# A seventh PSUM bank and reordered score matmuls in the mLSTM mixing, head norms ahead of the convolution's taps, gates' tanh in one piece

**Profile.** How to read it: one execution, slowest core, us unless ns; L and a number is a source line. 1 busy time by engine, 2 the same in 40 slices (tenths; PEclk the granted TensorE clock), 3 DMA queues, 4 the chain that set the end, 5 groups by cost and what they waited for, 6 DMA issues and landing times.

```text
span 2133.1 us, 29631 instructions
## 1 busy us (share of the span) xinstructions
PE 1982.6 (93%) x12343; PEld 1619.2 (76%) x12343; DVE 972.2 (46%) x1661; ACT 815.9 (38%) x1412; POOL 117.0 (5%) x221
## 2 busy tenths in 40 slices
PE   4999999999999788999999999999999995889898
PEld 2777799987776456878888887867999985678766
DVE  1315411132222575254444324544765469555564
ACT  1324322233222143144333213554654353555464
POOL 5210000000101110000000000000000000000000
PEclk7999999999999888999999999999999998889999
DMA  7665444444553111313333322222566643235311
GB/s 244 206 209 152 139 156 151 149 126 132 157 159 108 40 40 40 98 51 99 95 93 96 97 84 75 74 71 80 156 181 176 205 137 100 60 80 131 100 40 40
DMA packets 360357, 246.69 MB, mean 116 GB/s; under 512 B 28199, under 2 KB 344085, under 8 KB 360224
## 3 DMA queue, kind: packets, MB, share of 16 engines
q1 hardware_dynamic: 342288, 186.51, 30.4%
q0 software_dynamic: 17616, 58.09, 8.8%
q10 hardware_dynamic: 320, 0.20, 0.0%
HBM read 239.50 MB, written 5.24 MB: 115 GB/s over the span
## 4 chain that ended last, share of the span: by engine, by line
PE 82%; DVE 10%; ACT 5%; issue 2%; DMA 2%; POOL 0%; ACTq 0%; DVEq 0%; POOLq 0%
PE bank L430 19%; PE bank L432 18%; PE bank L431 18%; PE bank L493 3%; PE bank L494 3%; PE bank L495 3%; PE bank L613 2%; PE bank L1224 2%; DVE t L1942 2%; DVE t L392 1%; PE bank L1104 1%; DMA t<-in_ada_w 1%; ACT t L766 1%; DVE t L1997 1%; PE bank L1332 1%
## 5 line engine op out<-in xcount | busy, mean ns | idle before, releaser
L430 PE MATMUL bank<-t,t 128*128 128x512 f32 (+1 forms) x2308 | 812.4, 352 | 20.6 <-DVE t L392 6.7
L431 PE MATMUL bank<-t,t 128*128 128x512 f32 (+1 forms) x2308 | 786.9, 341 | 0.0
L432 PE MATMUL bank<-t,t 128*128 128x512 f32 (+1 forms) x2308 | 786.6, 341 | 0.0
L383 ACT ACTIVATE t<-t 128x1024 fp32r<-128x1024 f32 (+3 forms) x358 | 360.1, 1007 | 782.4 <-PE bank L432 573.6
L392 DVE TENSOR_TENSOR t<-t,t 128x1024 fp32r<-128x1024 f32 (+3 forms) x358 | 412.0, 1161 | 534.6 <-ACT t L383 534.3
L430 PEld LDWEIGHTS bank<-t,t 128*128 128x128 f32 x2308 | 441.5, 191 | 112.2 <-issue 51.2
L432 PEld LDWEIGHTS bank<-t,t 128*128 128x128 f32 x2308 | 441.7, 191 | 49.5
L431 PEld LDWEIGHTS bank<-t,t 128*128 128x128 f32 x2308 | 442.2, 192 | 48.3 <-issue 2.9
L493 PE MATMUL bank<-t,t 128*128 128x256 f32 (+1 forms) x608 | 177.7, 292 | 5.9 <-DVE t L841 4.0
L494 PE MATMUL bank<-t,t 128*128 128x256 f32 (+1 forms) x608 | 173.2, 285 | 0.0
L495 PE MATMUL bank<-t,t 128*128 128x256 f32 (+1 forms) x608 | 173.0, 285 | 0.0
(11 more groups left out here) (323 smaller groups left out, 1773.6 us busy)
## 6 DMA issues: line engine op xcount, KB each, us to landing
t<-in_ffn_w_in SPq DMA_DIRECT2D x88, 512.0 KB, 3.9
t<-in_ada_w POOLq DMA_DIRECT2D x80, 512.0 KB, 4.2
t<-in_m_w_v SPq DMA_DIRECT2D x32, 512.0 KB, 4.5
t<-in_m_w_qk SPq DMA_DIRECT2D x32, 512.0 KB, 4.8
t<-in_ffn_w_out SPq DMA_DIRECT2D x32, 512.0 KB, 4.1
t<-in_e_w_in SPq DMA_DIRECT2D x28, 512.0 KB, 3.8
t<-in_o_w_in SPq DMA_DIRECT2D x18, 512.0 KB, 3.8
t<-in_ada_w SPq DMA_DIRECT2D x16, 512.0 KB, 6.1
```

The source lines that it names most:

```text
L383: e.activation(whi[wts.part[n]][:, 0:m], raw[wts.slot[n]][:, 0:m], ACT.Copy).then_inc(s["w_hi"], 1)
L430: e.matmul(o, wh[:, k, :], hi(kk), start=kk == 0, stop=False, skip_group_check=True)
L431: e.matmul(o, wh[:, k, :], lo(kk), start=False, stop=False, skip_group_check=True)
L432: t = e.matmul(o, wl[:, k, :], hi(kk), start=False, stop=kk == K - 1, skip_group_check=True)
```

**Starting point.**

| what | before |
|---|---|
| median of three runs | 2134.76 us (2132.29 to 2135.2) |
| profiled execution | 2134.82 us, span 2133.1 us |
| TensorE busy in the span | 1982.6 us (93%) |
| VectorE, ScalarE busy | 972.2 us (46%), 815.9 us (38%) |
| head 1: sums (L1176), filler (L347), one spreading (L1188) | 1.96, 1.60, 1.06 us |
| head 1: VectorE on one spreading (L1211, L1213), addition (L1215) | 1.22 + 0.68, 1.76 us |
| taps (L1942), median of one | 476 ns, 120 of them from 1745.2 us on |
| weight split on VectorE (L392) in `eqk` | 1.14 us |
| TensorE waiting for the head norms' L2003, 1740 to 1885 us | 21.8 us, 4 times |

**Computes.**

```python
# mLSTM, per head and direction
wmat = jnp.exp(dmat - mj[..., None]) * jnp.einsum("bhjd,bhsd->bhjs", qc, kc)
den = g * jnp.einsum("bhjd,bhd->bhj", qc, n) + jnp.sum(wmat, -1)
h = num / jnp.maximum(jnp.abs(den), jnp.exp(-mj))[..., None]
...
# second block, even layer
y_a = _conformer_conv(u_val, u_gate, a_conv_w[i], a_conv_b[i], a_ln_g[i], a_ln_b[i]) * jax.nn.silu(z_a)
q = _rmsnorm(_split_heads(q_b, N_HEADS), b_qnorm_g[i])
k = _rmsnorm(_split_heads(k_b, N_HEADS), b_knorm_g[i])
...
# second block, odd layer
gates = jax.nn.sigmoid(g_c.astype(jnp.float32)).reshape(bsz, slen, 3, N_HEADS)
```

**Change tried.** The pool of banks gets a seventh bank from the mLSTM on. There the order on TensorE becomes: next head's bases, this head's sums, next head's scores, this head's spreading. In the side steps of VectorE the head norm's piece goes ahead of the taps; a step takes half a tap (two channel groups), and two halves in `eqk`. The gate of `eza` is copied chunk by chunk and its tanh is taken once over all four chunks, with one product on VectorE, before the taps that are still left. The small gates of the last layer are copied, and their sigmoid is made from one tanh after the projection `ov`.

```diff
+            bank.join(6)
+            pe_bases(e, 0)
             pe_scores(e, 0)
             pe_weighed(0)
             for h in range(4):
                 if h < 3:
+                    pe_bases(e, h + 1)
+                pe_sums(e, h)
+                if h < 3:
                     pe_scores(e, h + 1)
-                pe_sums(e, h)
+                pe_shares(e, h)
                 if h:
                     pe_head_squares(e, h - 1)
...
     def step(self, n=1):
         for _ in range(n):
-            next(self.along, None)
             while self.queue:
                 try:
                     next(self.queue[0])
                     break
                 except StopIteration:
                     self.queue.pop(0)
+            for _ in range(self.rate):
+                next(self.along, None)
...
-                yield
+                    if c % 2:
+                        yield
...
-            act_fm(e, "eza", C4, lambda m, ps: act_gate(e, 0, "eza", m, ps), beside=4)
+            act_fm(e, "eza", C4, lambda m, ps: empties(e.activation(ZA[:, m, :], ps[:, 0:TC], ACT.Copy, scale=0.5), ("eza", m)), beside=4)
+            for m in range(4):
+                wait_emptied(e, ("eza", m))
+                wait_emptied(e, ("eu", m))
+            e.activation(SIG[:], ZA[:], ACT.Tanh).then_inc(s["sig"], 1)
...
-                empties(e.activation(GTS[:, j, :], ps[:, P:P + 24], ACT.Sigmoid), ("ov", m, j))
+                empties(e.activation(GTS[:, j, :], ps[:, P:P + 24], ACT.Copy, scale=0.5), ("ov", m, j))
             act_tm(e, "ov", OV, 2, evac, beside=True)
             act_side.flush()
+            wait_emptied(e, ("ov", 1, 1))
+            e.activation(GTS[:], GTS[:], ACT.Tanh).then_inc(s["sig"], 1)
...
             dve_side.along = dve_taps(e)
+            dve_side.rate = 2
             dve_fm(e, "eqk", EQK, None, beside=2)
+            dve_side.rate = 1
...
-            dve_fm(e, "eza", C4, None, beside=4, after=lambda m: dve_gate(e, 0, "eza", m - 1) if m else None)
-            dve_gate(e, 0, "eza", 3)
+            dve_fm(e, "eza", C4, None, beside=4)
+            e.wait_ge(s["sig"], 1)
+            e.scalar_tensor_tensor(out=ZA[:], in0=SIG[:], scalar=1.0, in1=ZA[:], op0=ALU.add, op1=ALU.mult).then_inc(s["z_silu"], 1)
             dve_side.finish_along()
...
+            e.wait_ge(s["sig"], 3)
+            e.tensor_scalar(GTS[:], GTS[:], 0.5, 0.5, ALU.mult, ALU.add).then_inc(s["gts"], 1)
```

More of the change, by code:

```diff
@@ L59 @@
 hn2_sq hn2_pe hn2_sqrt hn2_nr hn2_spread hn2_done
-sig z_silu y_hi y_lo ya ya_hi ya_lo
+sig gts z_silu y_hi y_lo ya ya_hi ya_lo
 hd_score hd_neg hd_exp hd_share hd_share_act hd_turn hd_mix hd_close
@@ L115, in __init__ @@
         self.idle = deque(range(n))
-        self.uses = [0] * n
+        self.uses = [0] * 8
         self.at = {}
@@ L123, in take, with join @@
         return b, self.uses[b]
+    def join(self, b):
+        self.idle.append(b)
     def give(self, key):
@@ L183, in __init__ @@
         self.along = iter(())
+        self.rate = 1
     def step(self, n=1):
         for _ in range(n):
-            next(self.along, None)
             while self.queue:
@@ L246, in program @@
         ada_in = [ctx.enter_context(nc.semaphore(f"ada_in{i}")) for i in range(2)]
-        emptied = [ctx.enter_context(nc.semaphore(f"emptied{i}")) for i in range(6)]
+        emptied = [ctx.enter_context(nc.semaphore(f"emptied{i}")) for i in range(7)]
         pbank = [ctx.enter_context(nc.psum_tensor(f"bank{i}", [P, 512], F32)) for i in range(8)]
@@ L1086, in program, with pe_bases @@
         RS0 = T(WK + 30720, [P, TT])
-        def pe_scores(e, h):
+        def pe_bases(e, h):
             for z in range(2):
@@ L1096, in pe_scores @@
                 e.matmul(ps[:], sel, NM[r, :], start=True, stop=True, skip_group_check=True).then_inc(s["mx_base"], 1)
+        def pe_scores(e, h):
             bs = [pe_open(e, ("score", h, i)) for i in range(3)]
@@ L1179, in pe_sums, with pe_shares @@
             bank.give(("sum", h))
+        def pe_shares(e, h):
             for z in range(2):
@@ L2217, in dve_heads @@
                 low()
-        SILU = [0, 4, 8, 9, 13]
-        TANHED = {0: (ZA, SIG), 1: (ZB, SIG), 3: (ZD, ZS), 4: (ZC, ZS)}
+        SILU = [0, 1, 5, 6, 10]
+        TANHED = {1: (ZB, SIG), 3: (ZD, ZS), 4: (ZC, ZS)}
         def act_gate(e, n, st, m, ps):
             z, th = TANHED[n]
-            if n == 0:
-                wait_emptied(e, ("eu", m))
-            elif n == 3:
+            if n == 3:
                 e.wait_ge(s["z_silu"], SILU[3])
             else:
-                e.wait_ge(s["z_silu"], SILU[n - 1] + m + 1)
+                e.wait_ge(s["z_silu"], 1 if n == 1 else SILU[n - 1] + m + 1)
             e.activation(z[:, m, :], ps[:, 0:TC], ACT.Copy, scale=0.5)
@@ L2307, in dve_conformer @@
             yield
-            e.wait_ge(s["sig"], 1)
+            e.wait_ge(s["sig"], 2)
             e.scalar_tensor_tensor(out=CY[:], in0=SIG[:], scalar=1.0, in1=CY[:], op0=ALU.add, op1=ALU.mult
@@ L2499, in dve_compressed_scores @@
             e.wait_ge(s["dve_step"], n_dve)
-            wait_emptied(e, ("ov", 1, 1))
+            e.wait_ge(s["gts"], 1)
             den = DEN.rearrange("p (h j) -> p h j", j=2)
```

**Predicted.** The prediction took TensorE to set the end nearly everywhere, so the change is worth what it takes from TensorE's waits. Mixing 6, convolution 5 and last layer 4 us sum to 15 us, so about 2120 us, range 2109 to 2129.

**Outcome.** Faster: a run takes 0.77% less time than it did.

| what | before | after |
|---|---|---|
| median | 2134.98 us (4 runs, 2132.29 to 2136.1) | 2117.05 us (4 runs, 2115.92 to 2119.51) |
| ratio | | 0.9923, 95% interval 0.9908 to 0.9938 |
| span of the profiled execution | 2133.1 us | 2117.8 us |
| TensorE busy | 1982.6 us | 1980.0 us |
| ScalarE busy | 815.9 us | 808.2 us |

A forecast was written before the change was run, and what follows sets the result against it.

The forecast's parts named there:

- 6 us in the mixing: Mixing of the heads: seventh bank and sums ahead of scores save about 1.9 us for each of heads 0 to 2.
- 5 us in the convolution's layer: Convolution: norms first and half taps end `eza` some 13 us earlier; leftover work takes 8 to 9 us; net 5 us.
- 4 us in the last layer: Chain into the last norm: two table loads leave, one of 1.28 us, where TensorE waits 5.43 us; 4 us counted.
- The second half: Last layer, spreading behind the last norm's wait: took 1.98 us, against 1.09 after shorter waits; part of the 4 us.
- The other side: Before the even layer's attention: leftover taps and tanh cost TensorE about 10 us net, other gains smaller; about 2138 us; slower 0.04.

**Why the prediction was right in its sum, and wrong in its terms.**

The prediction was 2120 us (2109 to 2129), from 6 us in the mixing, 5 us in the convolution's layer and 4 us in the last layer. Measured were 2117.05 us and a ratio of 0.9923 (0.9908 to 0.9938). The main cause is TensorE's shorter path from one head's scores to its mixing: from head 1's bases to head 3's sums the traces show 98.58 us before and 90.73 after, 7.85 of the 15.3 us between the two profiled executions: 4.3 us less waiting, and 3.5 us less for the same matmuls at a better clock. The convolution's layer gave 6.0 us more.

- **Mixing, 6 us: too small.** The prediction let the sum come from waits alone: no 1.91 us ahead of the second spreading, and the maximum and reciprocal hidden under the scores. The waits on TensorE fell by 4.3 us (17.7 to 13.4) and not by 6: part of what left one place came back as 2.53 us ahead of the mixing, where VectorE's addition ends last. The other 3.5 us are the same matmuls at a better granted clock, 0.91 in place of 0.88, a term that the prediction didn't have. Bank and order share the gain of this stretch: with the bank alone it took 94.31 us, with the order alone 94.43 us, so 4.27 and 4.15 us, against 7.85 for both. There the bank's share is waits, and the order's is half waits and half clock. Over the whole kernel the bank alone gave more, 9.0 us (6.2 to 11.7) against 4.5 us (2.3 to 6.6) for the order alone, at a median granted clock of 0.970 against 0.966 before; where in the kernel the bank's further gain lies stays open.
- **Convolution's layer, 5 us: right in its steps, 6.0 us measured.** Norms ahead of the taps, together with half taps, cut TensorE's waits for the norms from 21.8 to 11.8 us; the gate's projection ended 14.3 us earlier after the first tap (13 were forecast); and tanh, product and leftover taps then held the convolution's mean for 9.1 us (8 to 9 were forecast), of which TensorE waits 5.2. The second half, that a shorter wait would leave TensorE at its full clock, failed: the spreading behind it took 1.97 us, as before (1.98), and the clock stayed at half (0.50, the 1.2 GHz level) for some 9 us, where it had been some 4. With filler matmuls put into that wait the spreading took 1.09 us and the stretch 22.16 us in place of 26.52, so the clock is what took the gain. With the small gates changed alone the clock came back after some 3 us and the stretch took 23.61 us in place of 26.71, and over ten executions that kernel was 2.6 us faster (0.2 to 4.9); so the loss isn't there each time, and 0.2 us is the figure of one execution.
- **The other side.** The leftover taps and the whole tanh in one row were named as the way to a slower kernel, at about 10 us of new wait. They cost 5.2 us and were paid for twice over by the norms.

That the sum came within 3 us of the median is in part luck: by the two profiles its errors cancel, some 3 us too little for the mixing with its last head, 1 too little for the convolution's layer, nearly 4 too much for the last layer. The four parts of the change, each alone in the kernel before, gave 9.0 us (bank), 4.5 us (order), 4.3 us (convolution) and 2.6 us (small gates), some 20 us together against 16.4 us for the whole by its ratio; the intervals are too wide to say whether the gains overlap. Open is how often the clock comes back early, for a profile shows one execution.

**What to carry to other kernels.**

Where a matmul's bank must be emptied by the engine that is also the next link of the chain, one more bank takes a wait away only down to that engine's own chain (here 1.91 us ahead of the second spreading went, and 2.53 us ahead of the mixing came); look which end comes last afterwards. Put a chain of small cross-engine steps ahead of bulk work on the engine that serves both, and gather functions of one table so that no load falls between two steps of that chain. In this kernel a wait on TensorE shortened by 2.6 us gave 0.2 us in one profile and 3.1 in another, by how long the lower clock lasted behind it: count the time at the lower clock as a term of its own, and fill the wait if it can't be closed.

**What the runs showed of the hardware.**

In the last layer a wait of the same 2.81 us, after the same instructions, was followed by half clock (0.50) for some 3 us in one kernel and some 9 us in another, with TensorE busy nearly throughout (1.94 of the first 2 us in the one, 3.83 of the first 4 in the other). The Trainium skill, "TensorE: Matmul & The Clock Gate", section "The HAM clock gate", says that the number of slow matmuls at the start varies from run to run of one kernel; the traces agree, for restarts in the middle of kernels with the same mixing: the last head's, 32 matmuls, took 13.3 us in three profiles with the old mixing and 10.56 us in a fourth. The stretches with waits and clock pattern alike repeat closely: head 1's bases to head 3's sums took 98.58, 98.57 and 98.58 us in three profiles of the old mixing, and 99.55 in a fourth.
